# Edges between the stages of a two-block transformer kernel: order of the first norm, of top-k rounds and of filled groups; two banks for one fill; the negated row maximum made by the mask operation

**Trace summary.** One profiled execution on the slowest core, in us unless ns is written; L12 is line 12 of the kernel. 1 busy time (PEld: TensorE's weight loads), 2 busy tenths in 40 slices (PEclk: granted clock), 3 DMA queues, 4 the chain that ended last, 5 costly groups with the idle time before them and its releaser, 6 DMA issues.

```text
span 2434.9 us, 37898 instructions
## 1 busy us (share of the span) xinstructions
PE 2374.5 (98%) x15330; PEld 2080.3 (85%) x15330; DVE 1124.3 (46%) x1747; ACT 842.0 (35%) x1298; POOL 918.5 (38%) x382
## 2 busy tenths in 40 slices
PE   7989998999999999999999999999999999999999
PEld 6888888999999999898988888766657888888887
DVE  4795433465352533455644525352474336422222
ACT  4224423432222233554322224443444334322222
POOL 3321123344444442222444444432224555444443
PEclk9999999999999999999999999999999999999999
DMA  4121112223222232111223232311212332222332
GB/s 170 70 69 37 54 65 84 70 87 104 87 86 99 91 104 75 53 36 56 86 101 104 86 102 91 106 68 54 85 53 87 104 110 99 104 103 86 104 103 87
DMA packets 33420, 208.09 MB, mean 85 GB/s; under 512 B 3706, under 2 KB 6420, under 8 KB 9240
## 3 DMA queue, kind: packets, MB, share of 16 engines
q1 hardware_dynamic: 29552, 202.00, 24.1%
q10 hardware_dynamic: 3752, 4.41, 0.6%
HBM read 204.27 MB, written 2.12 MB: 85 GB/s over the span
## 4 chain that ended last, share of the span: by engine, by line
issue 60%; POOL 23%; PE 16%; POOLq 1%; DMA 0%; ACT 0%; DVE 0%; SPq 0%; DVEq 0%; ACTq 0%
POOL wl L2437 23%; PE ps L391 14%; PE ps L344 1%; PE ps L326 1%; POOLq L2436 0%; POOLq L2441 0%; DMA raw<-in_w_all 0%; ACT L429 0%; ACT wh L429 0%; PE ps L487 0%; DVE X L462 0%; SPq L2404 0%; DVEq L462 0%; ACTq L428 0%
## 5 line engine op out<-in xcount | busy, mean ns | idle before, releaser
L2437 POOL TENSOR_TENSOR wl<-raw,wh 128x1024 fp32r<-128x1024 f32 x376 | 918.1, 2445 | 1499.9 <-ACT wh L429 1499.7
L429 ACT ACTIVATE wh<-raw 128x1024 fp32r<-128x1024 f32 x376 | 395.2, 1054 | 774.9 <-PE ps L391 505.1
L391 PE MATMUL ps<-Hh,wl 128*128 128x264 f32 (+2 forms) x1736 | 480.7, 325 | 0.0
L391 PE MATMUL ps<-Hl,wh 128*128 128x264 f32 (+2 forms) x1736 | 480.6, 325 | 0.0
L391 PE MATMUL ps<-Hh,wh 128*128 128x264 f32 (+2 forms) x1736 | 480.5, 325 | 0.0
L391 PEld LDWEIGHTS ps<-Hh,wh 128*128 128x128 f32 x1736 | 291.8, 188 | 28.3
L391 PEld LDWEIGHTS ps<-Hh,wl 128*128 128x128 f32 x1736 | 291.1, 188 | 27.7
L391 PEld LDWEIGHTS ps<-Hl,wh 128*128 128x128 f32 x1736 | 291.1, 188 | 27.5
L344 PE MATMUL ps<-Hh,wh 128*128 128x264 f32 (+1 forms) x1056 | 282.0, 331 | 3.3 <-DVE arena L363 2.9
L344 PE MATMUL ps<-Hl,wh 128*128 128x264 f32 (+1 forms) x1056 | 257.3, 307 | 0.0
L344 PE MATMUL ps<-Hh,wl 128*128 128x264 f32 (+1 forms) x1056 | 257.2, 307 | 0.0
(11 more groups left out here) (256 smaller groups left out, 2841.0 us busy)
## 6 DMA issues: line engine op xcount, KB each, us to landing
raw<-in_w_all SPq DMA_DIRECT2D x188, 1024.0 KB, 4.8
X<-in_xT SPq DMA_DIRECT2D x4, 528.0 KB, 9.1
arena<-scratch ACTq DMA_DIRECT2D x2, 1024.0 KB
arena<-in_extra ACTq DMA_DIRECT2D x2, 528.0 KB
out<-X SPq DMA_DIRECT2D x1, 1024.0 KB, 4.3
out<-X SPq DMA_DIRECT2D x4, 256.0 KB, 2.0
arena<-in_extra ACTq DMA_DIRECT2D x2, 264.0 KB
cst<-in_consts SPq DMA_DIRECT2D x1, 448.0 KB, 10.8
```

The costliest lines, as they stand in the source:

```text
L391: mm = pe.matmul(ps[:, 2 * j + h + bank, 0:c1 - c0], w[:, j, k, :], moving(x, blk, c0, c1), start=(at == 0 and part == 0), stop=(at == len ...
L429: act.activation(wh[:, j], raw[:, j // 2, :, P * (j % 2):P * (j % 2) + P], ACT.Copy).then_inc(hi_split, 1)
L2437: pool.tensor_tensor(wl[:, j], raw[:, j // 2, :, P * (j % 2):P * (j % 2) + P], wh[:, j].bitcast(F32), ALU.subtract).then_inc(split_ready[j ...
```

**Timings so far.**

| what | us |
|---|---|
| median of 3 runs | 2444.31 |
| the profiled execution, time | 2436.71 |
| its span | 2434.9 |
| PE busy | 2374.5 (98%) |
| DVE, ACT, POOL busy | 1124.3, 842.0, 918.5 |
| PE busy in 0 to 25 | 9.58 of 25 |
| sparse attention: last k group of the stage before ends, first scores start | 146.2, 149.50 |
| same: one top-k round on 384 columns (maximum 0.56, value load 0.09, replacement 0.54, in steps of) | 1.25 |
| retention tables: ACT orders the four transfers | 265.28 |
| same: last matmul of the attention, then first k group of the retention's gate | 263.91, 265.15 |
| same: ACT's copy for the last two value products: idle of PE before them | 2.02, 1.39 |
| last two steps of the sliding window: idle of PE before three groups | 3.29, 0.69, 0.70 |

**Computes.**

```python
def rmsnorm(x, g):
    xf = x.astype(jnp.float32)
    y = xf * lax.rsqrt(jnp.mean(jnp.square(xf), axis=-1, keepdims=True) + EPS)
    return (y * g.astype(jnp.float32)).astype(x.dtype)
...
def swa_attention(q, k, v, sinks, bias):
...
    s = jnp.einsum('bnqhgd,bnjhd->bnhgqj', qb, kb).astype(jnp.float32) * d ** -0.5
    s = s + bias.astype(jnp.float32).reshape(Hkv, G, W, 2 * W)
...
    s = jnp.where(valid[None, :, None, None], s, -jnp.inf)
    sink = jnp.broadcast_to(sinks.astype(jnp.float32).reshape(1, 1, Hkv, G, 1, 1),
                            s.shape[:-1] + (1,))
    p = jax.nn.softmax(jnp.concatenate([s, sink], axis=-1), axis=-1)[..., :-1]
    out = jnp.einsum('bnhgqj,bnjhd->bnqhgd', p.astype(v.dtype), vb)
    return out.reshape(B, S, Hq * d)
...
        merged = (g[:, :, 0] * jnp.einsum('bsw,wd->bsd', y_fox, w_fox_out[l])
                  + g[:, :, 1] * jnp.einsum('bsw,wd->bsd', y_conv, w_conv_out[l])
                  + g[:, :, 2] * jnp.einsum('bsw,wd->bsd', y_mlstm, w_mlstm_out[l])
                  + g[:, :, 3] * jnp.einsum('bsw,wd->bsd', y_swa, w_swa_out[l]))
```

**Change tried.**

- First norm: the product that makes the bias tables stands behind the fourth k group of the first three units (it stood behind the second), and ACT copies its result out after all eight blocks of the norm, not before the third.
- Top-k of the fourth query tile (i = 3): the last three of 14 rounds and the mask made from them move from before the last evacuation of the stage to the first attention step; the rounds of the next tile shift by one step.
- Attention steps: the mask operation writes the negated scores and accumulates a minimum, which is the negated maximum; the exponential takes scale -1. The separate negation goes, and in the sliding window a maximum, a negation and an addition with the sinks go; ACT takes the sink's exponential once for each head. The sinks are negated once.
- The last two steps of both attentions (n = 20, 21 and 16, 17) hold k groups: the first gate unit of the retention, four k groups each, and the first output unit of the merge, two each.
- Retention, second half: the units of the output product alternate between two pairs of banks, and four k groups stand ahead of the waits for the rotation.

```diff
--- before.py
+++ after.py
@@ -327,7 +328,7 @@
                                            start=(k == 0 and part == 0), stop=(k == KB - 1 and part == 2))
                     if k == KB - 1:
                         mm.then_inc(unit_done[j], 1)
-                if k == 1 and len(group[1]) == 3 and before is not None:
+                if k == 3 and len(group[1]) == 3 and before is not None:
                     tables_product(pe, dsa_views()["tables"])
                 if k == NORM_AT and len(group[1]) == 3:
                     if before is not None:
@@ -498,7 +499,6 @@
                 if stage is None and b == 2:
                     for j in (2, 3):
                         split_hi(act, j, 16)
-                    tables_store(act, dsa_views()["tables"])
                 if stage is None:
                     act.wait_ge(x_landed[b // 2], 16)
                 else:
@@ -514,6 +514,8 @@
                 if both:
                     ins = act.activation(views[2][:, b % 4], x, ACT.Square, scale=param("g_final", b))
                 sq_made.by(ins)
+            if stage is None:
+                tables_store(act, dsa_views()["tables"])
             sq_used.take(act, "act", 4)
             j, _ = unit(*first)
             rms_sum.take(act, "act")
@@ -799,8 +801,8 @@
             return dict(L=L, PT=PT, D=D, **pairs_small(small))
 
         def pairs_small(small):
-            views = (small[:, 4 * a:4 * a + 4].rearrange("p (a h) -> p a h", a=2) for a in range(5))
-            return dict(zip(("mx", "nm", "sm", "rc", "es"), views))
+            views = (small[:, 4 * a:4 * a + 4].rearrange("p (a h) -> p a h", a=2) for a in range(4))
+            return dict(zip(("nm", "sm", "rc", "es"), views))
 
         def sums_bank(done, m):
 
@@ -852,10 +854,11 @@
                     act.wait_ge(sig["p_logits"].sem, done + n + 1)
                     for hh in range(2):
                         lg = p["L"][0:R, a, hh, 0:K]
-                        ins = act.activation(lg, lg, ACT.Exp, bias=p["nm"][0:R, a, hh:hh + 1],
+                        ins = act.activation(lg, lg, ACT.Exp, scale=-1.0, bias=p["nm"][0:R, a, hh:hh + 1],
                                              accum_out=p["sm"][0:R, a, hh:hh + 1])
-                    if c["sink"] is not None:
-                        ins = act.activation(p["es"][:, a], p["es"][:, a], ACT.Exp)
+                        if c["sink"] is not None:
+                            ins = act.activation(p["es"][:, a, hh:hh + 1], c["sink"][hh], ACT.Exp, scale=-1.0,
+                                                 bias=p["nm"][0:R, a, hh:hh + 1])
                     sig["p_exp"].by(ins)
                 if fill:
                     fill(n, 1)
@@ -883,18 +886,10 @@
                         v.wait_ge(sig["p_turned"].sem, done + n - 1)
                     for hh in range(2):
                         ins = v.tensor_tensor_reduce(
-                            out=p["L"][0:R, a, hh, 0:K], in0=c["src"][hh], in1=c["add"][hh], scale=1.0,
-                            scalar=-3.4e38, op0=ALU.add, op1=ALU.max, accum_out=p["mx"][0:R, a, hh:hh + 1])
-                    dve.by(ins)
-                    dve.last(v)
-                    if c["sink"] is None:
-                        sig["p_logits"].by(v.tensor_scalar(p["nm"][0:R, a], p["mx"][0:R, a], -1.0, None, ALU.mult))
-                    else:
-                        dve.by(v.tensor_tensor(p["mx"][:, a], p["mx"][:, a], c["sink"], ALU.max))
-                        dve.last(v)
-                        dve.by(v.tensor_scalar(p["nm"][:, a], p["mx"][:, a], -1.0, None, ALU.mult))
-                        dve.last(v)
-                        sig["p_logits"].by(v.tensor_tensor(p["es"][:, a], c["sink"], p["nm"][:, a], ALU.add))
+                            out=p["L"][0:R, a, hh, 0:K], in0=c["src"][hh], in1=c["add"][hh], scale=-1.0,
+                            scalar=3.4e38 if c["sink"] is None else c["sink"][hh],
+                            op0=ALU.add, op1=ALU.min, accum_out=p["nm"][0:R, a, hh:hh + 1])
+                    sig["p_logits"].by(ins)
                 if fill:
                     fill(n, 1)
                 if n < N:
@@ -1014,6 +1009,8 @@
         INDEX = {12 + 4 * m: m for m in range(16)}
         VTURN = {78 + 3 * n: n for n in range(5)}
 
+        G0_BANK = (F_BANK, T_BANK, F_BANK, T_BANK)
+
         def a_bank(u):
             return F_BANK + 2 * ((u - AFILL) % 2)
 
@@ -1061,6 +1058,12 @@
                     pe.wait_ge(acc_free[(BFILL - 1) % 4], (BFILL - 1) // 4 + 1)
                 if n == 16:
                     pe.wait_ge(acc_free[(BFILL + 7) % 4], (BFILL + 7) // 4 + 1)
+                if n >= 20:
+                    u = PLAN["b_g0"].first
+                    if n == 20:
+                        pe.wait_ge(sig["p_logits"].sem, 20)
+                    for k in range(4 * (n - 20), 4 * (n - 20) + 4):
+                        woven_group(pe, u, k, G0_BANK[0], u - 1)
 
             pairs_pe(pe, dsa_cases(d), d["p"], 0, fill)
 
@@ -1160,7 +1163,7 @@
                     woven_evac(v, AFILL + b, a_bank(AFILL + b), dst[b // 4][0][:, b % 4, :], dst[b // 4][1])
                 if tick >= 74 and tick % 2 == 0:
                     r = (tick - 74) // 2
-                    top_k(3, r, r + 1 if tick < 94 else ROUNDS)
+                    top_k(3, r, r + 1)
             turned_all(v, "dve")
             made = [(d["rvT"], b) for b in range(4)] + [(d["rq"], 0), (d["rq"], 1), (d["rk"], 0), (d["rk"], 1)]
 
@@ -1169,7 +1172,14 @@
                     a, b = made[n // 2]
                     woven_evac(v, BFILL + n // 2, F_BANK, a[:, b, :])
 
-            pairs_dve(v, dsa_cases(d), d["p"], 0, fill, lambda n: n < 7 and top_k(4, 2 * n, 2 * n + 2))
+
+            def between(n):
+                if n == 0:
+                    top_k(3, 11, ROUNDS)
+                elif n < 8:
+                    top_k(4, 2 * n - 2, 2 * n)
+
+            pairs_dve(v, dsa_cases(d), d["p"], 0, fill, between)
 
 
         class Fill:
@@ -1199,7 +1209,7 @@
         R_FILL, R_OUT = 2, 4
         RET_PIECES = [(hh, *p) for hh in range(2) for p in PIECES]
         RET_TABLES = (16 + 64, 16 + 80)
-        G0_BANK, ROT_BANK = (2, 4, 2, 4), (0, 6, 0, 6)
+        ROT_BANK = (0, 6, 0, 6)
 
         def ret_groups(g):
 
@@ -1212,12 +1222,18 @@
         def ret_block(g, i):
             return 4 * (1 - g) + i
 
+        def ret_bank(u):
+
+            b = u - PLAN["a_out"].first
+            return R_OUT if 0 <= b < 8 and b % 2 == 0 else R_FILL
+
         def ret_fill_pe(pe, u, k, ks):
-            before = PLAN["b_g0"].first + 2 if u == PLAN["b_q1"].first else u - 1
+            before = PLAN["b_g0"].first + 3 if u == PLAN["b_q1"].first else u - 1
             if ks == KB:
                 woven_group(pe, u, k, R_FILL, before)
             else:
-                woven_group(pe, u, k, R_FILL, before, (YBLK[T1](Yh), YBLK[T1](Yl)), ks - 1)
+                before = u - 2 if u > PLAN["a_out"].first else PLAN["b_v1"].end - 4
+                woven_group(pe, u, k, ret_bank(u), before, (YBLK[T1](Yh), YBLK[T1](Yl)), ks - 1)
 
         def ret_fill_act(act, u, k, ks):
             if k == ks - 1:
@@ -1236,7 +1252,8 @@
             if 0 <= b < PLAN["a_out"].units:
                 v.wait_ge(unit_done[u % 4], u // 4 + 1)
                 x = cols(X[:, b, :], T1)
-                v.tensor_tensor(x, ps[:, R_FILL:R_FILL + 2, 0:264], x, ALU.add).then_inc(acc_free[u % 4], 1)
+                bank = ret_bank(u)
+                v.tensor_tensor(x, ps[:, bank:bank + 2, 0:264], x, ALU.add).then_inc(acc_free[u % 4], 1)
 
         def rot_pe(pe, d, g, n, bank):
             x = d["qk"][g][n // 2][:, n % 2, :]
@@ -1295,11 +1312,10 @@
         def ret_first_pe(pe):
             d = ret_views()
             u = PLAN["b_g0"].first
-            pe.wait_ge(sig["p_logits"].sem, 20)
             for n in range(4):
                 if n == 1:
                     pe.wait_ge(sig["p_lo"].sem, 20)
-                for k in range(KB):
+                for k in range(KB if n else 0):
                     woven_group(pe, u + n, k, G0_BANK[n], u + n - 2 if n >= 2 else u - 1)
                 if n == 0:
                     pe.wait_ge(tables_landed.sem, RET_TABLES[0])
@@ -1311,14 +1327,13 @@
             d = ret_views()
             if g == 0:
                 pe.wait_ge(sig["rot_done"].sem, 3)
-            else:
+            fill(4 if g else 2)
+            if g:
                 pe.wait_ge(sig["rot_done"].sem, 8)
                 pe.wait_ge(sig["ret_std"].sem, 2)
-            fill(2)
-            if g:
                 pe.wait_ge(acc_free[(PLAN["b_v1"].end - 1) % 4], (PLAN["b_v1"].end - 1) // 4 + 1)
             turn_pe(pe, v_jobs(d["vT"][g], d["V"], T1, 4), lambda n: fill(2) if n < 4 else None, base=0)
-            fill(4)
+            fill(2 if g else 4)
             turned_all(pe, "pe")
             pe.wait_ge(sig["rot_done"].sem, 4 * g + 4)
             if g:
@@ -1331,6 +1346,8 @@
```

(43 more changed lines are left out.)

**Predicted.** PE, busy 98% of the span, was taken as the limit, so only its pauses and half-speed stretches could be won back; -5.3 - 3 + 3 - 8 - 2.5 - 5 = about -21 us, or 2424 us, 8 in 10 between 2416 and 2433.

**Effect.** Run time went down by 1.2%.

The changed kernel takes 2412.74 us, the median of 4 runs (2410.66 to 2415.04), against 2443.37 us before (4 runs, 2439.01 to 2444.58). The medians differ by 30.6 us; the ratio, estimated over all runs of both kernels, is 0.9884, 95% interval 0.9872 to 0.9896: 1.2% faster, which is some 28 us. The two profiled executions differ by 26.05 us (2436.71 and 2410.66).

A forecast was written before the change was run, and what follows sets the result against it.

The forecast's parts named there:

- The mask operation, the step that failed: Sliding window: 16 shorter chains of DVE take about half of some 5 us of waits, -2.5 us.
- Top-k, -3 forecast: Top-k stage: three rounds of 1.25 us leave the last evacuation's way; 3.3 us wait falls to about 1, DVE keeps part.
- The retention's start, +3 forecast: First rotation: tables ordered about 1 us later, PE stands some 6 us, then runs slowly, worth 2; +3 us.
- First norm, -5.3 forecast: Kernel's start: idle of 3.2 us waiting for Hl goes, and 2.1 us lost at clock 0.50 behind it; -5.3 us.
- Two pairs of banks for the output units of the retention, -8 forecast: Retention's second half: 3.8 us of waits for X go, four k groups cover a 2.6 us wait, slow stretch goes; -8.
- Merge products in the window's last two steps, -5 forecast: Window's last two steps: 2.7 us of products fill waits, half of 3.3 us lost to slow clock returns; -5 us.

**Why the prediction was right in direction and too small.**

The kernel became some 28 us faster by the ratio of 0.9884 (the medians, 2443.37 and 2412.74 us, differ by 30.6). The forecast was 21 us and 2424 us, with 2416 to 2433 as its range. The main cause of the outcome is one part: the mask operation that delivers the negated maximum itself. Alone, it took the kernel from 2438.96 to 2429.38 us, and in the stages that it touches its trace shows 13.9 us, against 26.05 us by which the changed kernel's profiled execution was shorter. The forecast gave it 2.5.

- **The mask operation, the step that failed.** It was priced as sixteen shorter chains in the sliding window worth half of PE's waits there, and the sparse attention was left out. Measured: 5.5 us in the sliding-window steps, 1.1 at their end, 7.3 in the sparse attention and behind it. The operations removed take 0.17 us each when nothing disturbs them, but 13 of them (7 negations, 6 maxima) lasted 0.8 to 2.3 us, each until the end of a POOL weight split that ran at the time. With the negation merely moved to ACT, the chain as long as before, 6.2 of the 7.3 us came back: 2.7 us of idle PE, and two stretches at half clock worth 3.4 us, one of them behind a pause that stayed, for a reason that is not shown. In the sliding window it was not separated how much is the wait for POOL and how much the shorter chain. The long instances could be read in the trace of before: group means of 568 and 635 ns for two operations on 128x2 beside 170 and 161 ns for their likes.
- **Top-k, -3 forecast** for three rounds moved out of the way of the stage's last evacuation. Wrong. With all of the change but this part, the kernel took 2410.62 us, and its span was 2409.0 us beside 2408.8: the part gains nothing that shows. The 3.3 us wait before the first scores became one of 3.5 us a step later. The forecast counted that DVE would keep a part back; it kept all, in part because two small operations there (2.12 us instead of 0.36) again lasted until the end of a POOL split. The stage still gained 3.7 us, which looks like a hit and is luck: its gain came from the mask operation.
- **The retention's start, +3 forecast,** since the gate unit's k groups, moved ahead, no longer hide the transfer of the rotation's tables. Right in sign and mechanism: the tables' wait grew from 0.44 to 6.0 us, and the stretch lost 2.3 us against before. ACT's order of the tables, forecast to come 1 us later, came 0.7 us later against before, and 2.4 us later against the kernel that has all other parts. With the gate unit put back behind the attention, and all other parts kept, the kernel took 2408.95 us; by the traces this part costs 4.6 us, though with four runs each the intervals of the times overlap. The forecast's bookkeeping against before hid this, since the mask operation alone already shortened those last steps (2.4 us).
- **First norm, -5.3 forecast.** Right: -5.0. The 3.2 us wait and the half-clock stretch behind it both went. No run has this part alone; the three traces with it are 4.4 to 5.0 us ahead at 73 us, the others between 1.1 ahead and 0.9 behind.
- **Two pairs of banks for the output units of the retention, -8 forecast.** Right: -8.4, and -8.5 in the trace of this part alone, whose medians give 5.8 us (2438.96 to 2433.15). About 1.7 of it is a half-clock stretch, which the trace of the merge products alone lacks although it has the pause before it.
- **Merge products in the window's last two steps, -5 forecast.** Right: -5.7, of which 4.4 are the moved merge products and the returned clock, and 1.1 the shorter chain.
- **The parts together.** Taken from the traces as above, they give -5.0 (first norm), 0 (top-k), +4.6 (retention's start), -8.4 (banks), -13.9 (mask operation) and -4.4 (merge products): -27.1 us, where the two profiled executions differ by 26.05.
- **The base of the sum.** The terms came from a trace of 2436.71 us and were taken off a median of 2444.31 us. The kernel before has two groups of times: of the 28 runs beside the experiments, 15 took 2436.1 to 2439.6 us at a mean clock of 0.991 to 0.993, and 13 took 2442.8 to 2445.4 us at 0.989 or 0.990. The changed kernel has 2411 us at 0.996 and 2415 us at 0.994. So about half of the miss (11.3 us) is the terms (26.05 against 21), and the rest is that the median of before stood 7.6 us above its trace and the median of after only 2.1. What makes the upper group is not shown for the kernel before, none of whose executions of over 2440 us has a trace. The kernel with the mask operation alone gives a hint: its trace is of an execution of 2429.60 us, where two others took 2423.43 and 2424.68, and it has two half-clock stretches more than before's in a part of the kernel where nothing is gained or lost otherwise, worth 6.4 us.

**What to carry to other kernels.**

Before an operation of two columns is called cheap, look at its longest instance and at what POOL does at that moment (here each of the long ones ended with a POOL split); in a chain that PE waits for, take such operations out, fold them into a neighbour, or give them to ACT. A pause that is filled earlier than the thing it hides (here a transfer ordered after the last step) comes back elsewhere: ask of each moved piece what it was hiding. When rounds are moved past a wait, follow them to the next wait on the same engine, and take the base of a sum and its terms from the same execution.

**What the runs showed of the hardware.**

Half-clock stretches come also without a pause of PE, and not in every trace. In the middle of the kernel the trace of the mask operation alone has three of them, in which PE was busy throughout at a granted clock of 0.51 or 0.52; only the second has a wait shortly before it (0.70 us, ending at 1658 us):

```profile
1594.00:1601.00 7.00, 7.00 (x15) 4.05 (x14) 0.00 (x0) 2.82 (x2) 1.58 (x1) 0.51 0.21 87
1662.00:1669.00 7.00, 7.00 (x26) 5.70 (x25) 0.79 (x2) 2.34 (x3) 0.00 (x0) 0.52 0.31 131
1676.00:1683.00 7.00, 7.00 (x16) 4.70 (x15) 0.00 (x0) 1.02 (x1) 0.10 (x1) 0.51 0.00 0
```

Before's trace has one there (near 1665 us, after a wait of 0.70 us). The kernel with the merge products alone has the same three. The two more account for the 6.4 us that both lose in the middle: 3.2 us each, near 1603 and 1680 us of before's time. That such stretches are also why the medians of these two kernels gain less than their traces show for the parts (9.6 against 13.9 us, 3.4 against 4.4) is likely, but most of the executions have no trace. What sets them off was not tested.

DVE waited for POOL, to the end of the split, in 13 of 13 long instances of the two attentions. Two more negations of the kernel before, in the attention of the middle (2.2 us at 1615.6 us and 0.9 us at 1625.8 us), ended with a split in the same way, and taking them out gained nothing there: such a wait costs time only where PE waits for its result. DVE's mask operation, with one input in PSUM and one in SBUF, never lasted over 0.71 us in either kernel. This agrees with the Trainium skill, "SBUF — State Buffer", section "Who interferes with whom", by which a DVE operation with at most one SBUF input, outside the 2-port modes, does not contend with GpSimd.
